# Further rounds of experts with more than 64 tokens: a later wait for the second matrix, and a turn and a copy in two parts

### What is the reference?

```python
D_MODEL, SEQ, DEPTH, N_EXPERTS, TOP_K, EXPERT_FF = 1024, 256, 2, 16, 2, 512
...
    gate = jnp.sum(jax.nn.one_hot(expert_id, N_EXPERTS, dtype=f32) * top_w[..., None], axis=1)
...
    for e in range(N_EXPERTS):
        hid = jax.nn.silu(t @ w1[e]) * (t @ w3[e])
        out = out + gate[:, e:e + 1] * (hid @ w2[e])
```

### What does the change do?

In a further round TensorE waits for w2 just ahead of the second product, inside the loop, instead of ahead of the loop. The picks are turned as soon as they are chosen, ahead of the wait for the activations. VectorE copies the turned activations first and the turned picks after them, each with a semaphore; TensorE waits for the picks' copy ahead of the scatter. Elsewhere the two turns follow each other as before.

```diff
...
@@ -1381,7 +1381,8 @@
                         dve.wait_ge(more_silu, X + 1)
                         v.tensor_tensor(hidx, silx, bank(6 - 2 * (e % 2))[:, S:2 * S], ALU.mult).then_inc(more_hidden, 1)
                         dve.wait_ge(more_turned, X + 1)
-                        v.tensor_copy(tsbx, bank(7)).then_inc(more_turns_read, 1)
+                        v.tensor_copy(tsbx[:, S:2 * S], bank(7)[:, S:2 * S]).then_inc(more_turns_read, 1)
+                        v.tensor_copy(tsbx[:, 0:S], bank(7)[:, 0:S]).then_inc(more_picks_read, 1)
 
             norm(N_MIX0)
             norm_T(N_MIX0)
@@ -1774,10 +1775,13 @@
                 def w13(e, r):
                     return spare[r] if e % 3 == 2 else ring[:, w13_slot(L, e, r), :]
 
-                def turn(sel, hidden, done):
+                def turn_picks(sel):
 
                     for b in range(TB):
                         t.transpose(bank(7)[:, b * P:(b + 1) * P], sel[:, b, :], ident)
+
+                def turn_hidden(hidden, done):
+
                     for m in range(2):
                         ins = t.transpose(bank(7)[:, S + m * P:S + (m + 1) * P],
                                           hidden.rearrange("p (r m) -> p m r", m=2)[:, m, :], ident)
@@ -1820,7 +1824,8 @@
                     if e >= 1:
                         pe.wait_ge(pturn_ready, 2 * (L * NE + e))
                         pe.wait_ge(gate_ready, L * NE + e)
-                    turn(pgate[e % 2], hid, t_done)
+                    turn_picks(pgate[e % 2])
+                    turn_hidden(hid, t_done)
 
                 def scatter_pair(i):
 
@@ -1841,16 +1846,18 @@
                     to = 6 - 2 * (e % 2)
                     x0, x1 = rounds(t, e)
                     with pe.If(x1 > x0):
-                        wait_w2(e)
                         with pe.Fori(x0, x1) as X:
                             pe.wait_ge(more_tokens, X + 1)
                             for r in range(2):
                                 first(e, w13(e, r), r, hselx, to, more_products)
                             pe.wait_ge(more_chosen, X + 1)
+                            turn_picks(pgatex)
                             pe.wait_ge(more_hidden, X + 1)
-                            turn(pgatex, hidx, more_turned)
+                            turn_hidden(hidx, more_turned)
+                            wait_w2(e)
                             pe.wait_ge(more_turns_read, X + 1)
                             second(e, tsbx[:, S:2 * S], bank(to), 0, more_out)
+                            pe.wait_ge(more_picks_read, X + 1)
                             pe.wait_ge(more_out_read, X + 1)
                             for b in range(TB):
                                 for o in range(2):
```

More of the change, by code:

```diff
@@ L326, in build @@
             more_turned more_turns_read more_out more_out_read more_done more_step base_ready hi_split lo_split
-            dense_ready gathered hd_act hd_dve hd_pad gate_ready ylo_ready late_done late_read tail_zero u_ready shifted_in taps_done""".split()
+            dense_ready gathered hd_act hd_dve hd_pad gate_ready ylo_ready late_done late_read tail_zero u_ready shifted_in taps_done more_picks_read""".split()
         (x_in, mem_in, small_in, mixc_in, early_in, t5_stored, t5_in, fgain_in, out_done, piece_hi, piece_lo,
@@ L339, in build @@
          more_done, more_step, base_ready, hi_split, lo_split, dense_ready, gathered, hd_act, hd_dve,
-         hd_pad, gate_ready, ylo_ready, late_done, late_read, tail_zero, u_ready, shifted_in, taps_done) = (sem(n) for n in names)
+         hd_pad, gate_ready, ylo_ready, late_done, late_read, tail_zero, u_ready, shifted_in, taps_done, more_picks_read) = (sem(n) for n in names)
         MORE_STEPS = 2
```

### What did one profiled run look like?

One profiled execution on the slowest core, in us unless ns is written; L12 is line 12 of the kernel. 1 busy time (PEld: TensorE's weight loads), 2 busy tenths in 40 slices (PEclk: granted clock), 3 DMA queues, 4 the chain that ended last, 5 costly groups with the idle time before them and its releaser, 6 DMA issues.

```text
span 1070.7 us, 15980 instructions
## 1 busy us (share of the span) xinstructions
PE 976.7 (91%) x6349; PEld 695.1 (65%) x6360; DVE 349.9 (33%) x721; ACT 343.0 (32%) x598; POOL 307.4 (29%) x293
## 2 busy tenths in 40 slices
PE   5999998999889999888799999899979997999994
PEld 4987887798665555455399785578856554455451
DVE  3251454303453333223400234332163332133134
ACT  5655314545511111101445433554531110011012
POOL 3875642755210000000197400464701000000000
PEclk9999999999989999999999999999989998999998
DMA  9994532430739999999986424244274999799740
GB/s 332 394 280 158 182 133 79 157 133 26 312 139 427 425 419 427 425 425 424 389 288 192 158 81 155 79 159 157 76 316 177 423 427 425 302 427 425 325 161 40
DMA packets 54677, 280.45 MB, mean 262 GB/s; under 512 B 2472, under 2 KB 3504, under 8 KB 38064
## 3 DMA queue, kind: packets, MB, share of 16 engines
q1 hardware_dynamic: 53088, 276.55, 65.9%
q10 hardware_dynamic: 1488, 2.48, 0.7%
HBM read 275.62 MB, written 1.06 MB: 258 GB/s over the span
## 4 chain that ended last, share of the span: by engine, by line
PE 73%; DMA 13%; DVE 6%; ACT 4%; issue 2%; SPq 1%; POOL 1%; DVEq 0%; ACTq 0%; POOLq 0%
PE ps L1469 22%; PE ps L1769 17%; DMA ring<-in_moe_w 12%; PE ps L1795 9%; PE ps L1485 3%; PE ps L1503 3%; PE ps L1490 3%; PE ps L1804 2%; PE ps L1714 1%; PE ps L1559 1%; PE ps L1698 1%; PE ps L1441 1%; PE ps L1753 1%; SPq L521 1%; PE ps L1541 1%
## 5 line engine op out<-in xcount | busy, mean ns | idle before, releaser
L654 POOL TENSOR_TENSOR arena_r<-ring,arena_r 128x512 fp32r<-128x512 f32 x112 | 145.5, 1309 | 189.8 <-ACT arena_r L704 183.7
L1769 PE MATMUL ps<-ring,arena 128*64 128x256 f32 x1536 | 180.1, 389 | 15.5 <-DMA ring<-in_moe_w 15.5
L1769 PEld LDWEIGHTS ps<-ring,arena 128*64 128x64 f32 x1536 | 111.8, 140 | 83.6 <-issue 35.0
L617 POOL COPY arena<-arena 128x256 f32 x64 | 24.0, 403 | 422.5 <-PE ps L1769 307.7
L654 POOL TENSOR_TENSOR vmem_r<-ring,kmem_r 128x512 fp32r<-128x512 f32 x80 | 106.6, 1348 | 77.8 <-ACT kmem_r L704 73.5
L1795 PE MATMUL ps<-ring,xs 128*64 128x512 f32 x384 | 89.4, 608 | 8.3 <-DVE xs L1328 4.5
L1342 DVE SCALAR_TENSOR_TENSOR hT_r<-ps,st,hT_r 64x512 fp32r<-64x512 f32 x64 | 48.0, 750 | 137.5 <-ACT hT_r L919 136.5
L704 ACT ACTIVATE arena_r<-ring 128x512 fp32r<-128x512 f32 x112 | 68.7, 631 | 64.3 <-PE ps L1469 64.3
L926 ACT ACTIVATE xs<-ps 128x256 f32<-128x256 f32 x32 | 12.3, 384 | 222.4 <-PE ps L1769 222.4
L1469 PE MATMUL ps<-arena_r,hT_r 128*128 128x512 f32 x256 | 69.7, 391 | 2.2 <-issue 2.2
L704 ACT ACTIVATE kmem_r<-ring 128x512 fp32r<-128x512 f32 x80 | 49.4, 629 | 57.0 <-PE ps L1469 56.8
(11 more groups left out here) (306 smaller groups left out, 1547.8 us busy)
## 6 DMA issues: line engine op xcount, KB each, us to landing
ring<-in_moe_w SPq DMA_DIRECT2D x66, 2048.0 KB, 18.1
spare<-in_moe_w SPq DMA_DIRECT2D x10, 2048.0 KB, 16.3
arena<-in_moe_w SPq DMA_DIRECT2D x10, 2048.0 KB, 20.8
extra<-in_moe_w SPq DMA_DIRECT2D x10, 2048.0 KB, 22.2
ring<-in_xa_wkv SPq DMA_DIRECT2D x7, 2048.0 KB, 11.7
ring<-in_even_w_in SPq DMA_DIRECT2D x6, 2048.0 KB, 20.5
ring<-in_odd_w_qkv SPq DMA_DIRECT2D x6, 2048.0 KB, 23.7
ring<-in_xa_wq SPq DMA_DIRECT2D x4, 2048.0 KB, 9.1
```

The costliest lines, as they stand in the source:

```text
L617: g_.tensor_copy(hsel[:, k, (e % 2) * CAP:(e % 2 + 1) * CAP], hd[:, k, bass.ds(at, CAP)]).then_inc(hsel_ready, 1)
L654: g_.tensor_tensor(lo, ring[:, slot(L, u), k * 512:(k + 1) * 512], hi.bitcast(F32), ALU.subtract).then_inc(piece_lo, 1)
L1769: ins = t.matmul(bank(to)[64 * c:64 * c + 64, r * S:(r + 1) * S], tokens[:, k, :], w[:, k, c, :], start=(k == 0), stop=(k == KD - 1))
```

### What were the times without the change?

| what | value |
|---|---|
| median of 3 runs | 1078.42 us (1070.79 to 1080.13) |
| the profiled execution's own time, its span | 1072.49 us, 1070.7 us |
| mean granted clock of TensorE | 0.98 |
| TensorE matmul busy | 976.7 us (91%) |
| VectorE, ScalarE, GpSimd busy | 349.9, 343.0, 307.4 us |
| chain that ended last | TensorE 73%, DMA 13%, VectorE 6% |
| of it, waiting for expert weights in the ring | 12% |
| further rounds in the trace | 2, ending near 925 and 1006 us |

### Did it help?

The kernel now needs 1.2% less time.

| | before | after |
|---|---|---|
| median, lowest, highest | 1079.09 us, 1070.79, 1080.13 (4 runs) | 1062.24 us, 1060.82, 1063.66 (4 runs) |
| profiled execution: time, span | 1072.49 us, 1070.7 us | 1062.60 us, 1060.8 us |
| TensorE matmul busy | 976.7 us (91%) | 981.5 us (93%) |
| chain that ended last | TensorE 73%, DMA 13% | TensorE 79%, DMA 8% |
| first products waiting for a ring weight | 15.5 us | 5.4 us |

The measured ratio is 0.988, with a 95% interval of 0.984 to 0.992: the change makes the kernel faster, by 0.8 to 1.6%. Such a ratio need not equal the quotient of the medians beside it (1062.24 / 1079.09 is 0.984). A later series of 25 runs of the kernel before had a median of 1074.93 us (1068.14 to 1079.47); beside it the kernel after is 12.7 us faster.

A forecast was written before the change was run, and what follows sets the result against it. It took the kernel there to be bound in turn by the expert weight stream from HBM and by TensorE once a matrix landed. Gains of 10.0 and 4.6 us, together 14.6, gave 1064 us, range 1056 to 1070.

The forecast's parts named there:

- the turn and copy: Each further round: turning the picks earlier (half of 0.41 and 0.40) and copying half of 0.69 first gains about 0.6 us.
- the slow products of the second round: Second further round: the 64 products behind the idle time, 8.81 us against about 7.2 at full clock, gain 1.6 us.
- First round: First further round in the second layer: 7.9 idle time, 1.5 slow products and about 0.6 turn and copy, together 10.0 us.
- Idle time: First further round: TensorE's 7.9 us idle for a second matrix that the next products don't read goes away.
- Slow products: First further round: the 64 products behind the idle time, 8.71 us against about 7.2 at full clock, gain 1.5 us.
- Second round: Second further round: idle time, slow products, turn and copy gain 2.4 + 1.6 + 0.6 = 4.6 us, if its matrix lands in time.
- The stream comes forward: End of first round: a slot freed 10 us earlier spares 5.9 us of standstill; second landing moves from 988.2 to about 982.3.
- both gains add: Both further rounds: the second landing precedes its need at about 985, so the gains total 14.6 us, all on the path.
- The fear that the idle time would only move: Stream doesn't speed up, weights wait elsewhere, longer loop body costs TensorE fetches and waits: 1080 us; no chance of its own.

### Why was the prediction right, and which sizes in it were off?

**The cause.** A further round had waited for the expert's second matrix ahead of its first products, which don't read it. With only this wait moved behind them, and nothing else changed, the kernel took 1062.11 us, ratio 0.987 (0.982 to 0.991). The whole change took 1062.24 us. With only the turn and the copy taken apart it took 1072.91 us, ratio 0.9985 (0.9957 to 1.0014). The late wait is the change's gain; the rest is worth about 0.4 us a round. The forecast had this cause right. What was off are sizes: the turn and copy, the slow products of the second round, and the median that it started from.

**First round, forecast 10.0 us.** Measured 10.04: from the second half of expert 7's first products until the ordinary order goes on, 29.13 us became 19.09. The terms, against their forecasts:

- Idle time, 7.9 us: it vanished whole. The forecast had the second product start just behind the landing of its matrix. It had no need to wait for it: it started 912.41 - 899.78 = 12.63 us into the stretch, and in the kernel before the matrix landed 11.36 us into it (907.39 - 896.03), at the end of this piece of the chain of waits (start, duration, what):

```profile
878.88 28.50 DMA ring<-in_moe_w
```

- Slow products, forecast 1.5 us: 1.8. Rows of 3.67 us (32 products) and, behind the idle time, 8.71 us (64, at a granted clock of 0.69) became one row of 10.58 us (96): 3.67 + 8.71 - 10.58 = 1.80.
- Turn and copy, forecast 0.6 us: 0.4 (19.50 us with them whole, 19.09 apart, both with the late wait). The two halves that the forecast names, of 0.41 + 0.40 and of 0.69, add to 0.75 and not to 0.6, and both were too large. The two turns had overlapped: together they took 0.65 us (917.61 + 0.40 - 917.36), and the activations' turn alone now takes 0.50, so 0.15 is saved. Half of the copy's columns cost 0.425 us, not 0.35, since each copy has a part that doesn't shrink: 0.425 - (0.692 - 0.425) = 0.158 us. TensorE's wait ahead of the scatter also grew, from 0.70 to 0.78 us.
- A term that the forecast did not have: with the late wait alone the idle time ahead of the second product was 0.88 us where it had been 0.78. So about 0.1 us goes back for the wait inside the loop.

On the copy: the Trainium skill, on the page "VectorE: DVE Perf Modes", in the section on the TRN2 errata, has a vector instruction that reads PSUM cost 120 cycles beside its elements, at 0.96 GHz, so an estimate of 0.125 us. The traces agree on the slope (256 columns in 0.267 us), while the fixed part measured here is 0.158.

**Second round, forecast 4.6 us more.** Measured 4.82 against the trace that the forecast was made from: the stretch from the end of the first one to the same place behind the second further round went from 80.88 us to 76.06. The wait for the matrix is gone in both rounds. The 1.6 us for slow products belonged to that one execution: the unchanged kernel, traced again, took 7.13 us for them and not 8.81, and against this trace the second round gives 3.1 us. This term was counted as if it came with every execution. Of the 3.1 us, 1.8 are the idle time ahead of the products, and 0.7 lie ahead of the round: TensorE had stood 0.81 us there with no cause in the profile (0.30 in the first trace of the kernel before), and in the changed kernel it did not. Why is open.

Ahead of the further products of these traces, the 64 were slow (8.7 to 9.0 us) behind every idle time of 5.4 us and more. Of the three idle times near 2 us they were slow behind 2.37 and not behind 1.86 and 1.79. These rows give no threshold: the second product of the kernel's last expert stood behind 2.26 or 2.27 us in all six traces, and its 16 products took 5.2 to 5.4 us in three of them and 3.65 in the others. The Trainium skill, page "TensorE: Matmul & The Clock Gate", Part 1, says of the slow matmuls at a kernel's start that their number varies between runs of one kernel (6, 11 or 14). The traces here agree in part: what the low clock costs differs between executions of one kernel, with 8.81 against 7.13 us for the same 64 products, but these stand near the kernel's end and not at its start.

**The stream comes forward.** Forecast: the weight stream no longer stands still for 5.9 us, so the second landing moves forward by as much, and both gains add. With the late wait in the first round only, the second matrix landed 6.5 us earlier, counted from the start of the first round's stretch (85.68 us and 92.14). The 5.9 us were the window from 918.00 to 925.20 alone; the next one is not full either, at a DMA share of 0.87, an estimated 0.9 us more (the last three numbers are granted clock, DMA share and GB/s):

```profile
925.20:932.00 6.80, 6.80 (x49) 3.32 (x48) 1.50 (x2) 1.36 (x2) 0.00 (x0) 1.00 0.87 330
```

TensorE, which in that run came 9.6 us earlier and had the wait ahead of its loop, idled for 5.38 us in place of 2.37. So the first round's gain outlasts a later DMA wait only as far as the stream moves; the rest is kept because the second round's wait is late too. In the changed kernel the second round's second product started 988.47 - 899.78 = 88.69 us behind the same start, 3.0 us later than a landing at 85.68: both gains add. The DMA share from the second product to the end of the first round is 0.99 where it had been 0.18.

**The time.** Forecast 1064 us from a median of 1078.42; measured 1062.24. The two stretches account for 14.9 us against the first trace of the kernel before and 13.0 against the second. The medians differ by 16.9 us with 4 runs of the kernel before and by 12.7 with its later 25. The kernel before varies over 1068 to 1082 us, and 12.7 lies beside the 13.0 of its second trace, so no run shows a further effect of the change. That the forecast came within 2 us is in part luck: the median that it started from lies 3.5 us above that of the 25 runs, and its gain of 14.6 us is 1.9 above the 12.7 measured against them; the two partly cancel. The fear that the idle time would only move was not borne out; with the second round's wait left early, 3.0 of the first round's 9.6 us did come back as idle time there.

### What carries over to other kernels?

A wait belongs at the first instruction that reads what is waited for; in a rare branch it is easy to leave it ahead of the whole branch, and one such wait cost 7.9 us. To price its removal, follow two things from the same place: the engine's own chain, and the transfer stream that its releases feed. If the stream had stood still meanwhile, about that much of the gain survives the next transfer wait; here the next landing came forward by 6.5 us where TensorE came 9.6 us earlier.

Don't book a slow-clock term behind a short idle time from one execution; a second trace of the same kernel shows whether it repeats.

### What did the runs show of the hardware that was not expected?

- The clock fell without any DMA wait ahead of it: with the late wait alone, 16 products of the second round's second product took 5.35 us behind idle times of 1.03 and 0.88 us, with a granted clock of 0.56 in the first 2.8 us of them. In the first round of the same trace, behind the same idle times, they took 3.65 us.
- The last scatter of the kernel, eight products behind a wait of 2.41 us, took 2.11 or 2.12 us in three of the six traces (both of the kernel before among them) and 3.42 to 3.55 in the other three. The 16 products ahead of it took 5.22 to 5.35 or 3.65 us, behind the same 2.26 or 2.27 us of idle time. Such differences come and go between executions. The kernel before spreads over 1068 to 1082 us, about as much as the change gains; what share of that these stretches make was not measured.
